# Four split-weight buffers and ten landing buffers in place of five and eight, in a three-sublayer encoder kernel

## The diff under test

Two constants change. The landing ring gets two more buffers, which take 16 KB in each partition; the ring of split weights loses one slot, which had `w_hi` and `w_lo` of 8 KB each. All waits on the two rings follow from these constants. No instruction that computes, and no order within an engine's program, changes.

```diff
 BLK = 2048
-RAW = 8
-WS = 5
+RAW = 10
+WS = 4
 TOK = (HALO + OWN, HALO + OWN, OWN)
```

## The program it belongs to

```python
def swiglu(h, w_gate, w_up, w_down):
    return (jax.nn.silu(h @ w_gate) * (h @ w_up)) @ w_down

def token_mixer(h, w_in, conv_w, conv_b, conv_ln_g, conv_ln_b, sinks, w_out):
    z = h @ w_in
    ...
    conv_out = conformer_conv(z[..., :o1], z[..., o1:o2], conv_w, conv_b, conv_ln_g, conv_ln_b)
    attn_out = swa_sink_attention(z[..., o2:o3], z[..., o3:o4], z[..., o4:], sinks)
    return jnp.concatenate([conv_out, attn_out], axis=-1) @ w_out

def reference(x, c, ada_w, ...):
    ...
        mod = (jax.nn.silu(c) @ ada_w[l] + ada_b[l]).reshape(B, 3 * N_SUB, 1, D_MODEL)

        def sublayer(x, i, fn):
            shift, scale, gate = mod[:, 3 * i], mod[:, 3 * i + 1], mod[:, 3 * i + 2]
            h = rms_norm(x, norm_pre[l, i]) * (1.0 + scale) + shift
            return x + RES_WEIGHTS[i] * gate * rms_norm(fn(h), norm_post[l, i])
        ...
```

## The kernel as it stood

| | |
|---|---|
| time, median of 3 runs | 454.2 us (452.76 to 454.52) |
| the profiled execution | 454.7 us, span 453.2 us on its slowest core, 445.2 us on its fastest |
| TensorE matmul busy | 418.9 us (92%) |
| VectorE busy | 322.6 us (71%) |
| ScalarE busy | 220.9 us (49%) |
| DMA | 120.39 MB, mean 266 GB/s |

### One profiled run, no edit

How to read it: one execution, slowest core, us unless ns; L and a number is a source line. 1 busy time by engine, 2 the same in 40 slices (tenths; PEclk the granted TensorE clock), 3 DMA queues, 4 the chain that set the end, 5 groups by cost and what they waited for, 6 DMA issues and landing times.

```text
span 453.2 us, 6538 instructions; the slowest of 8 cores (445.2 to 453.2 us)
## 1 busy us (share of the span) xinstructions
PE 418.9 (92%) x1992; PEld 315.4 (70%) x1992; DVE 322.6 (71%) x544; ACT 220.9 (49%) x331; POOL 20.6 (5%) x44
## 2 busy tenths in 40 slices
PE   4968999999999999999997998889988899999993
PEld 1335978677877687763497998765466788878882
DVE  2238865777775977765569999986679988768853
ACT  2076652434343433355733395562585555656631
POOL 1000000000000000000050250100000000000000
PEclk9995899999999999999898887768888888888887
DMA  7999999699999999999055995822989699999101
GB/s 204 301 358 334 338 345 331 197 317 336 349 336 330 343 283 323 338 349 310 4 153 199 294 332 233 256 116 103 314 289 315 176 323 350 347 346 348 63 0 46
DMA packets 16968, 120.39 MB, mean 266 GB/s; under 512 B 1891, under 2 KB 2019, under 8 KB 2468
## 3 DMA queue, kind: packets, MB, share of 16 engines
q1 hardware_dynamic: 16934, 119.97, 79.3%
HBM read 119.44 MB, written 0.52 MB: 265 GB/s over the span
## 4 chain that ended last, share of the span: by engine, by line
PE 71%; DVE 11%; issue 6%; DMA 5%; ACT 5%; DVEq 0%; ACTq 0%; SPq 0%
PE pgu L1166 16%; PE py L1225 9%; PE pgu L1164 7%; PE ph L1141 5%; PE ph L1237 5%; PE pgu L1308 4%; PE pgu L1313 4%; PE pgu L1309 4%; DVE w_lo L669 4%; DMA x_own_sb<-x_own 3%; PE py L1202 3%; PE py L1203 3%; PE py L1204 3%; DVE raw L684 2%; DMA raw<-ada 1%
## 5 line engine op out<-in xcount | busy, mean ns | idle before, releaser
L1166 PE MATMUL pgu<-h,w_hi 128*128 128x384 f32 (+1 forms) x464 | 150.5, 392 | 4.8 <-DVE gs L995 3.3
L669 DVE TENSOR_TENSOR w_lo<-raw,w_hi 128x2048 fp32r<-128x2048 f32 x64 | 145.3, 2284 | 13.4 <-ACT w_hi L423 13.4
L423 ACT ACTIVATE w_hi<-raw 128x2048 fp32r<-128x2048 f32 (+1 forms) x68 | 124.8, 1854 | 0.2 <-DMA raw<-w_in 0.2
L1164 PE MATMUL pgu<-h,w_lo 128*128 128x192 f32 (+1 forms) x406 | 106.2, 262 | 0.1
L1166 PEld LDWEIGHTS pgu<-h,w_hi 128*128 128x128 f32 x464 | 90.5, 200 | 11.1 <-issue 11.1
L1164 PEld LDWEIGHTS pgu<-h,w_lo 128*128 128x128 f32 x406 | 82.5, 203 | 0.5 <-issue 0.5
L684 DVE SCALAR_TENSOR_TENSOR raw<-raw,silu_c 128x1024 f32<-128x1024 f32 x52 | 62.7, 1220 | 11.7 <-DMA raw<-ada 11.7
L1141 PE MATMUL ph<-raw,silu_col 128*1 128x256 f32 x160 | 42.2, 427 | 6.1 <-DMA raw<-ada 6.1
L1225 PE MATMUL py<-raw,hf_buf 128*128 128x512 f32 x88 | 42.3, 605 | 0.0
L1308 PE MATMUL pgu<-w_hi,h 128*128 128x512 f32 x88 | 39.5, 449 | 2.1 <-DVE w_lo L669 1.2
L1141 PEld LDWEIGHTS ph<-raw,silu_col 128*1 128x1 f32 x160 | 14.1, 91 | 34.6 <-issue 23.8
(11 more groups left out here) (198 smaller groups left out, 484.2 us busy)
## 6 DMA issues: line engine op xcount, KB each, us to landing
raw<-ada SPq DMA_DIRECT2D x36, 1024.0 KB, 11.1
raw<-gu SPq DMA_DIRECT2D x22, 1024.0 KB, 15.7
raw<-dn SPq DMA_DIRECT2D x22, 1024.0 KB, 13.0
raw<-g SPq DMA_DIRECT2D x22, 1024.0 KB, 14.4
raw<-w_in SPq DMA_DIRECT2D x7, 1024.0 KB, 12.7
raw<-w_out SPq DMA_DIRECT2D x4, 1024.0 KB, 13.7
x_own_sb<-x_own SPq DMA_DIRECT2D x1, 512.0 KB, 15.8
y<-x_own_sb SPq DMA_DIRECT2D x2, 256.0 KB, 2.1
```

The source lines that it names most:

```text
L423: act_fn(split_of(b)[0][:, first:end], src[:, first:end], ACT.Copy).then_inc(hi_r, 1)
L669: TTo(lo, raw_at(b)[0], hi.bitcast(F32), ALU.subtract).then_inc(lo_r, 1)
L1164: mm(to, wlo[:, w], h_hi, start=False, stop=False)
L1166: last = mm(at, whi[:, w], h_k, start=k == 0, stop=k == KT - 1)
```

## Forecast, written ahead of the run

It took TensorE to bound sublayer one and fixed-order alternation of VectorE, ScalarE and TensorE the mixer's later half. Terms -3.7, +3.6, +3.2, +2.3 and +0.8 summed to about +6 us: 460.0 us, range 455.5 to 464.0.

## Measured

New time over old: 1.0092, so slower.

| | before | after |
|---|---|---|
| time, median | 454.36 us (452.76 to 455.13, 4 runs) | 458.29 us (457.56 to 461.59, 4 runs) |
| ratio to before, 95% interval | | 1.0092 (1.0069 to 1.0115) |
| the profiled execution: time, slowest core's span | 454.7 us, 453.2 us | 457.56 us, 456.0 us |

A forecast was written before the change was run, and what follows sets the result against it.

The forecast's parts named there:

- The gain: Mixer, near 233 us: VectorE's 3.69 us wait for an "ada" block's landing slot goes with ten landing buffers, -3.7 us.
- The third output-projection block: Mixer: the third w_out block's split waits for projection tile 11, so VectorE gets tile 10 later, +3.6 us.
- The split ahead of the softmax: Mixer: the split at 297.31 waits for two output rows; softmax starts 5.3 us later, 2.09 us idle absorbs part, +3.2 us.
- The second unit of sublayer two: Sublayer two, second unit: may lose 0.8 us more; no mechanism was spelled out.
- The last down block: End of kernel: its split waits for the last gate-up matmul (438.80), moving the final matmuls from 443.42 to 445.7, +2.3 us.
- the steady units: Sublayer two's regular units: the prediction gave no loss for them, naming only the second unit and the last down block.

## Afterwards

### Why the prediction was right, in part by luck, and which of its terms were wrong

**The main cause.** Taking the fifth split buffer away made ScalarE, which works in a fixed order, wait for TensorE ahead of a split that nobody needed yet, while the engines behind it needed ScalarE's next instruction. With four split buffers and the landing ring left alone, the kernel took 453.2 us against 444.3 on a second chip (ratio 1.0214, 1.0177 to 1.0250). There the wait ahead of two output-projection blocks, put alone into the kernel before, cost 2.65 us; the one ahead of the softmax 3.1 us; those of sublayer two 1.7 us. The two more landing buffers give part of that back. On the first chip the whole change measured +3.9 us (454.36 to 458.29, ratio 1.0092), where +5.8 us was predicted (460.0 us, range 455.5 to 464.0).

**The gain, -3.7 us predicted: right.** VectorE had waited 3.69 us for an "ada" block whose landing slot was held by a block not yet split. With ten slots the wait is gone, and on the slowest core the stretch from the mixer's input to the convolution's centring went from 57.1 to 53.7 us (-3.4). Over all cores the mean is -2.3 us, since the wait was 1.7 to 3.9 us depending on the core: the metric is the slowest core, which had a long one. With this one block held back in the changed kernel the stretch was 56.4 us again, as with eight landing buffers. On the second chip some 2.0 us of the gain reach the end: in executions in which no core's mean granted clock lay under 0.92, the changed kernel took 450.3 us in the mean, and 452.3 with the landing ring of eight or with the one block held back (four, seven and four executions, chosen afterwards).

**The third output-projection block, +3.6 us predicted: right place, too large, +2.0 us.** With four slots ScalarE's split of this block waits until TensorE has done tile 11 of the mixer's input projection, and what ScalarE then owes VectorE for tile 10 comes later. The term assumed that tile 11 ends 3.2 us after the convolution's centring, as the trace before suggested (283.3 against 280.1). There TensorE ran about half of the work on tiles 10 and 11 at a granted clock of 0.50, shortly after it had stood 1.64 us; no split waited for it, so it did not matter. In the changed kernel it had stood 1.63 us and ran this work at 0.81, and tile 11 ended near 277.9, 1.8 us behind the centring at 276.1. Windows of TensorE in these tiles (us, busy us, granted clock, DMA share, GB/s), first of the kernel before:

```profile
278.00:280.70 2.70, 2.70 (x15) 0.50 0.50 130
```

The same of the kernel after:

```profile
275.70:277.80 2.10, 2.10 (x17) 0.81 0.86 246
```

So the cost goes with the clock that happens to be granted: over the cores of the changed kernel the stretch from centring to tile 10 was 4.6 to 6.2 us on the first chip and 4.6 to 7.3 on the second, where before it was 3.4 us on every core. On the second chip, one core of the changed kernel that took 7.3 us and one that took 4.6 us had these windows over the same tiles, in this order:

```profile
277.00:281.00 4.00, 4.00 (x21) 0.50 0.69 199
```

```profile
273.00:277.00 4.00, 3.42 (x30) 1.00 0.55 184
```

**The split ahead of the softmax, +3.2 us predicted: right, +2.7 us.** The split of sublayer two's first gate-up block stands ahead of the softmax in ScalarE's program. ScalarE waited 5.70 us for two output rows (5.3 us of delay were predicted), and VectorE's 2.09 us of idle time ahead of the copied probabilities absorbed its share. Alone in the kernel before, on the second chip, this wait cost 3.1 us.

**The second unit of sublayer two, +0.8 us predicted: too small, +2.0 us.** (A unit is one of the eleven slices into which sublayer two's width is cut.) The delay itself was as said: TensorE's pause there grew from 1.35 to 2.04 us, and with it the step by 0.7 us. The term put the granted clock behind the pause at no cost. Behind the shorter pause the granted clock stayed at 0.81; behind the longer it was 0.50, the 1.2 GHz level, for 3 us, which cost another 1.3 us. Windows of TensorE behind that pause, before:

```profile
355.00:358.30 3.30, 3.30 (x14) 0.81 0.77 261
```

And after:

```profile
356.40:359.40 3.00, 3.00 (x9) 0.50 0.91 265
```

In those 3 us 9 matmuls are listed, against 14 in 3.3 us before. The Trainium skill, "TensorE: Matmul & The Clock Gate", section "What's actually happening", says that the array's clock falls to half when TensorE has been idle and rises with activity; this trace agrees, with 0.50 behind a pause of 2.04 us. Yet the length of a pause alone does not say what follows it: a unit earlier a pause of 1.85 us was followed by 0.81 on these two cores, and by 0.50 or 0.51 on cores 2, 5 and 7 of the kernel before. There it cost about 0.1 us at most, because the next pause shrank to 0.08 to 0.17 us; with four slots no core had such slack, and its next pause was 2.03 us or more. On the second chip the term looks otherwise: on the slowest cores the clock fell to 0.57 or 0.58 behind this pause with and without the waits (2.90 and 2.62 us), and the first units lost only 0.8 us.

**The last down block, +2.3 us predicted: wrong, 0.0 us.** The term took the buffer four places back to be that of the last gate-up block. At the end of the list there are no further gate-up blocks, so the four places go back past the last two gate-up blocks and one down block to the down block of two units earlier, and TensorE is done with that in time. ScalarE's timeline after shows the last split, released by output rows (L1204) and not by gate-up matmuls (L1313):

```profile
435.04 1.92 ACT L423 ACTIVATE w_hi<-raw 128x2048 fp32r<-128x2048 f32 x1 [0.97 <-PE py L1204]
```

The end of the kernel kept its shape: TensorE's 1.21 us of idle time ahead of the final matmuls is the same before and after, and from the third unit's transposes to the end it is 86.1 us in both. Nor did the steady units lose anything on this chip: some 12 of ScalarE's 29.5 us of new idle time lie there, and their step is 9.7 us before and after, as the prediction had it by leaving them out. That holds on these cores, with TensorE's clock at 0.81. On the second chip, with it at 1.00, the waits of sublayer two alone stretched the step from 8.54 to 8.76 us, 0.9 us over six units, about half of the 1.7 us that they cost.

**Why the total came out well all the same.** The five terms sum to +6.2 us; measured on the slowest cores they are -3.4, +2.0, +2.7, +2.0 and 0.0, +3.3 in sum. Two terms were too large and one too small, and the last, the false one, alone made the sum too high by 2.3 us. The clock, left out of the second unit's term, put 1.3 us back. That the time fell into the range is therefore luck in part: two of the four losses were right in their mechanism, a third lacked the clock, the fourth was not there, and errors of unlike sign met.

### What to carry to other kernels

A buffer ring shared by blocks of unlike consumers is sized by the worst place in the program's order, not by its steady state: here three irregular places lost 2.0 to 2.7 us each on the first chip. What the steady units absorb is not fixed either: with TensorE at a clock of 0.81 on one chip they lost nothing, at 1.00 on the other 0.2 us each. That the faster TensorE is what uncovered their waits is the likely reading; it was not tested alone. When a ring shrinks, list for each use which block lies that many places back, what frees it, and which instruction stands behind the wait on the same in-order engine; count through the irregular ends of the list too. A pause of TensorE is to be priced with the granted clock behind it, as traces show it, not by its length alone.

### What the runs showed of the hardware that was not expected

Two chips granted different clocks for the same work: in the profiled executions, from 400 to 425 us, the first chip's slower cores ran at 0.77 to 0.81 and all of the second chip's cores at 1.00. From the third unit's activation to the end of the last residual the changed kernel took 87.3 to 88.7 us on the first and 78.4 to 78.5 on the second. Within the first chip the kernel before had four cores (2 to 5, two of each die) at 1.00 in that window, while four stayed at 0.77 to 0.81; they ended up to 8 us earlier, so only the other four set the time. In the changed kernel's profiled execution all eight stayed at 0.77 to 0.81. Why is not shown.

The "ada" block landed late by unlike amounts on the eight cores, for the same program and the same 1 MB: VectorE waited 1.7 to 3.9 us for it on the first chip, 1.6 to 4.4 us on the second. In each pair of cores of the first chip (0 and 1, 2 and 3, and so on) one waited 1.7 to 1.9 us and the other 3.4 to 3.9.
